# Two narrow projections computed with the weights stationary and turned back

**Profile.** The page is one execution under the profiler, slowest core; times in us unless marked ns, Lnnn a source line. Parts: engine busy times, 40 slices in busy tenths (PEclk is TensorE's granted clock), DMA queues, the critical chain, the costliest instruction groups (busy, mean ns, idle before and its releaser), DMA issues.

```text
span 1552.7 us, 18335 instructions
## 1 busy us (share of the span) xinstructions
PE 1478.7 (95%) x6972; PEld 1080.8 (70%) x6972; DVE 925.3 (60%) x1148; ACT 794.7 (51%) x967; POOL 39.2 (3%) x51
## 2 busy tenths in 40 slices
PE   7989999999999999899999899998999999999977
PEld 6877888887788888678853588733788435886335
DVE  6776545545679786489920599500998206995015
ACT  5475444445566654568720488501787105874015
POOL 0000000000000450000000000000000000000000
PEclk9989999999999999889999999999999999999998
DMA  8415555544444411299989999999999999999991
GB/s 325 150 55 194 172 190 190 173 160 171 171 157 163 177 55 55 103 420 421 416 344 420 420 420 420 415 417 420 420 419 421 399 421 419 421 420 410 419 410 44
DMA packets 66142, 458.58 MB, mean 295 GB/s; under 512 B 8192, under 2 KB 8960, under 8 KB 11392
## 3 DMA queue, kind: packets, MB, share of 16 engines
q1 hardware_dynamic: 64752, 452.27, 73.0%
q0 software_dynamic: 1008, 4.19, 0.7%
q10 hardware_dynamic: 288, 0.87, 0.2%
HBM read 456.26 MB, written 1.05 MB: 295 GB/s over the span
## 4 chain that ended last, share of the span: by engine, by line
PE 79%; DMA 10%; DVE 5%; ACT 4%; issue 2%; SPq 0%; ACTq 0%; DVEq 0%
PE ps L2090 20%; PE ps L2092 20%; PE ps L2091 20%; DMA raw<-in_experts_dram 8%; PE ps L2653 8%; PE ps L2677 3%; DMA raw<-in_panels_dram 1%; PE ps L2336 1%; DVE wlo L1312 1%; PE ps L2072 1%; PE ps L2580 1%; DMA h<-in_x_dram 1%; PE ps L2505 0%; ACT whi L695 0%; DVE cv L1668 0%
## 5 line engine op out<-in xcount | busy, mean ns | idle before, releaser
L1312 DVE TENSOR_TENSOR wlo<-raw,whi 128x1024 fp32r<-128x1024 f32 (+2 forms) x187 | 223.4, 1212 | 170.8 <-ACT whi L695 169.2
L695 ACT ACTIVATE whi<-raw 128x1024 fp32r<-128x1024 f32 (+2 forms) x187 | 192.3, 1040 | 169.3 <-PE ps L2092 163.1
L1903 DVE TENSOR_TENSOR wlo<-raw,whi 128x1024 fp32r<-128x1024 f32 x192 | 228.8, 1223 | 55.4 <-ACT whi L1101 50.2
L1101 ACT ACTIVATE whi<-raw 128x1024 fp32r<-128x1024 f32 x192 | 200.5, 1060 | 59.1 <-PE ps L2092 36.1
L2090 PE MATMUL ps<-whi,xe_hi 128*128 128x512 f32 x448 | 177.6, 396 | 9.6 <-DVE wlo L1903 7.2
L2092 PE MATMUL ps<-whi,xe_lo 128*128 128x512 f32 x448 | 176.3, 393 | 0.0
L2091 PE MATMUL ps<-wlo,xe_hi 128*128 128x512 f32 x448 | 176.0, 393 | 0.0
L2090 PE MATMUL ps<-whi,xT_hi 128*128 128x512 f32 (+2 forms) x352 | 140.4, 399 | 5.6 <-DVE wlo L1312 2.3
L1957 DVE TENSOR_TENSOR act_e<-sg_e,ps 128x512 f32<-128x512 f32 (+1 forms) x16 | 9.9, 622 | 222.9 <-PE ps L2653 222.9
L2092 PE MATMUL ps<-whi,xT_lo 128*128 128x512 f32 (+2 forms) x352 | 137.9, 392 | 0.0
L2091 PE MATMUL ps<-wlo,xT_hi 128*128 128x512 f32 (+2 forms) x352 | 137.7, 391 | 0.0
(11 more groups left out here) (433 smaller groups left out, 2647.9 us busy)
## 6 DMA issues: line engine op xcount, KB each, us to landing
raw<-in_experts_dram SPq DMA_DIRECT2D x168, 1024.0 KB, 17.0
raw<-in_panels_dram SPq DMA_DIRECT2D x90, 1024.0 KB, 4.9
in_end<-in_experts_dram SPq DMA_DIRECT2D x28, 1024.0 KB, 17.9
in_xT_lo<-in_experts_dram SPq DMA_DIRECT2D x28, 1024.0 KB, 18.2
in_act<-in_experts_dram SPq DMA_DIRECT2D x28, 1024.0 KB, 17.8
hn<-in_experts_dram SPq DMA_DIRECT2D x28, 1024.0 KB, 17.2
in_pT<-in_experts_dram SPq DMA_DIRECT2D x28, 1024.0 KB, 17.1
in_aT_lo<-in_experts_dram SPq DMA_DIRECT2D x28, 1024.0 KB, 17.4
```

What stands on the lines that cost most here:

```text
L695: a.activation(whi[:, q % SPL, 0:n, 0:width], raw[:, ring(starts, i) % RAW, k:k + n, 0:width], ACT.Copy).then_inc(hi_done, 1)
L1101: a.activation(whi[:, q % SPL, :, :], panel[:, k:k + HK, :], ACT.Copy).then_inc(s.hi_done, 1)
L1312: v.tensor_tensor(wlo[:, q % SPL, 0:n, 0:width], raw[:, ring(starts, i) % RAW, k:k + n, 0:width], whi[:, q % SPL, 0:n, 0:width], ALU.subtr ...
L1903: v.tensor_tensor(wlo[:, q % SPL, :, :], panel[:, k:k + HK, :], whi[:, q % SPL, :, :], ALU.subtract).then_inc(s.lo_done, 1)
```

**Timings so far.**

| | before |
|---|---|
| median of three runs | 1550.96 us (1550.92 to 1554.3) |
| the profiled execution | 1554.58 us, span 1552.7 us |
| TensorE products busy | 1478.7 us, 95% |
| VectorE busy | 925.3 us, 60% |
| ScalarE busy | 794.7 us, 51% |
| mean granted TensorE clock | 0.978 |
| HBM read | 456.26 MB, mean 295 GB/s |

**Task.**

```python
SEQ, D_MODEL = 256, 1024

def even_layer(h, ...):
    u = rmsnorm(h, mix_norm) @ w_in          # columns q 512, k 128, v 128, qi 256, ki 64, wi 4, xg 512, xr 512
    q, k, v, qi, ki, wi, xg, xr = _split(u, ...)
    ...
    o_a = dsa_mixer(q, k, v, qi, ki, wi)     # the indexer scores keys with qi, ki, wi
    o_b = rglru_mixer(xg, xr, ...)
    h = h + jnp.concatenate([o_a, o_b], axis=-1) @ w_out
    h = h + swiglu(rmsnorm(h, ffn_norm), ffn_wg, ffn_wu, ffn_wd)
    return ple_add(h, p_i, ple_proj, ple_gate_norm, ple_gate)

def ssd_mixer(hn, w_in, conv_w, conv_b, dt_bias, a_log, ...):
    z, xbc, dt = _split(hn @ w_in, (2048, 3072, 32))
    xbc = jax.nn.silu(causal_dwconv(xbc, conv_w, conv_b))
    xs, bm, cm = _split(xbc, (2048, 512, 512))
    dt = jax.nn.softplus(dt + dt_bias)
    a_neg = -jnp.exp(a_log)
    y = ssd_chunked(xs, dt, a_neg, bm, cm)
    ...
    return y @ w_out

# odd_layer: ssd_mixer, then the best 2 of 8 SwiGLU experts for each token, then ple_add; rmsnorm at the end
```

**Patch.** Both narrow chunks swap their sides. The weights (68 or 32 columns) become the stationary side and all 256 tokens the moving side, so one product covers both token tiles: 24 matmuls a chunk in place of 48, and the sum lies turned in PSUM (columns of the projection on partitions). ScalarE copies it to SBUF without the row scale, two small products with the identity turn it back, one for each token tile, and ScalarE evacuates those with the row scale as before. The turning back of `ki_wi` stands between the two panels of `kv_qi`, that of `dt` in the middle of the first panel of `C`. The steps of `dt` on ScalarE and VectorE follow later for that, with the fourth half of `C` split by VectorE ahead of them, the exponential of `a_log` ahead of the evacuation, and one semaphore in place of three.

```diff
--- before.py
+++ after.py
@@ -72,6 +72,7 @@
         self.last = first + self.panels - 1
 
 
+NARROW_OF = {"ki_wi": NARROW, "dt": SH}
 LARGE, PAIRED = 4, 4
 LINE = "BSBSBSBS"
 RANK = [(LINE[:m].count("B") if kind == "B" else LARGE + LINE[:m].count("S")) for m, kind in enumerate(LINE)]
@@ -471,7 +472,8 @@
         fw_ps, fw_sb = sem("fw_ps"), sem("fw_sb")
         cv_raw, cv_done = sem("cv_raw"), sem("cv_done")
         bk_ps, bk_sb = sem("bk_ps"), sem("bk_sb")
-        dt_abs, dt_exp, dt_ln, dt_da = sem("dt_abs"), sem("dt_exp"), sem("dt_ln"), sem("dt_da")
+        narrow_sb, narrow_ps = sem("narrow_sb"), sem("narrow_ps")
+        dt_steps, dt_da = sem("dt_steps"), sem("dt_da")
         cum_ps, cum_sb, cum_exp = sem("cum_ps"), sem("cum_sb"), sem("cum_exp")
         cumT_part = sem("cumT_part")
         picked = sem("picked")
@@ -500,6 +502,14 @@
             c = ordered[number]
             return (chunk_act if c.evac == "act" else chunk_dve,
                     sum(o.evac == c.evac for o in ordered[:number + 1]))
+
+        def turned_back(name):
+
+            c = chunks[name]
+            return ps[:, c.banks + 1, 0:NT * NARROW_OF[name]].rearrange("p (t c) -> p t c", t=NT)
+
+        def narrow_T(name):
+            return (xc[0:NARROW, 0, :] if name == "ki_wi" else cumT_rest[0:SH, :])
 
         def expert_slot(m, n):
 
@@ -755,7 +765,14 @@
                 normed(u[:, :, b:b + chunks[name].width], taken(name), ACT.Copy, 0).then_inc(chunk_act, 1)
                 splits(ends[chunks[name].last] + SPL)
 
-            project("ki_wi")
+            def narrow_out(name):
+                c = chunks[name]
+                splits(ends[c.last] + LAG)
+                a.wait_ge(half_used, ends[c.last])
+                a.activation(narrow_T(name), ps[0:NARROW_OF[name], c.banks, 0:SEQ], ACT.Copy).then_inc(narrow_sb, 1)
+
+            narrow_out("ki_wi")
+            splits(ends[chunks["ki_wi"].last] + SPL)
 
             for i in range(2):
                 a.wait_ge(tp_ps, GROUP["ple"] + i + 1)
@@ -782,6 +799,8 @@
                     ps[:, 5:7, :].rearrange("p b (h k) -> p (b h) k", h=2)
                 a.activation(relu[:, :, 0:keys], src, ACT.Relu, scale=HD ** -0.5).then_inc(ix_relu, 1)
 
+            a.wait_ge(narrow_ps, 1)
+            normed(u[:, :, U_KI:U_KI + NARROW], turned_back("ki_wi"), ACT.Copy, 0).then_inc(chunk_act, 1)
             project("kv_qi")
             a.wait_ge(setup, 5)
             a.activation(c8[:, 3, :], c8[:, 2, :], ACT.Ln).then_inc(setup, 1)
@@ -945,13 +964,15 @@
                 normed(hn[:, :, (q % 2) * WC:(q % 2 + 1) * WC], src, ACT.Copy, 3).then_inc(chunk_act, 1)
 
             stage_in(0, "B")
-            normed(dts[:, 0], taken("dt"), ACT.Copy, 3).then_inc(chunk_act, 1)
+            narrow_out("dt")
+            a.activation(dts[:, 5, 0, :], par("a_log"), ACT.Exp).then_inc(dt_steps, 1)
             splits(ends[chunks["dt"].last] + SPL)
-            a.wait_ge(dt_abs, 1)
-            a.activation(dts[:, 2, :, :], dts[:, 1, :, :], ACT.Exp, scale=-1.0).then_inc(dt_exp, 1)
-            a.activation(dts[:, 5, 0, :], par("a_log"), ACT.Exp).then_inc(dt_exp, 1)
-            a.wait_ge(dt_ln, 1)
-            a.activation(dts[:, 3, :, :], dts[:, 1, :, :], ACT.Ln).then_inc(dt_ln, 1)
+            a.wait_ge(narrow_ps, 2)
+            normed(dts[:, 0], turned_back("dt"), ACT.Copy, 3).then_inc(chunk_act, 1)
+            a.wait_ge(dt_steps, 2)
+            a.activation(dts[:, 2, :, :], dts[:, 1, :, :], ACT.Exp, scale=-1.0).then_inc(dt_steps, 1)
+            a.wait_ge(dt_steps, 4)
+            a.activation(dts[:, 3, :, :], dts[:, 1, :, :], ACT.Ln).then_inc(dt_steps, 1)
 
             def forward_out(q):
                 a.wait_ge(fw_ps, q + 1)
@@ -1625,17 +1646,16 @@
             factor(3)
             turn_lo(3, 1)
             c = chunks["dt"]
-            splits(ends[c.last] + LAG)
+            splits(ends[c.last] + SPL)
             v.memset(pre[:, :, :, 0:3], 0.0)
             v.wait_ge(*evacuated(c.number))
             raw_dt, d1, d2, d3, d4, d5 = (dts[:, i, :, :] for i in range(6))
             step(v.tensor_tensor(raw_dt, raw_dt, par("dt_bias").unsqueeze(1).to_broadcast([P, NT, SH]), ALU.add))
             step(v.tensor_scalar(d3, raw_dt, -1.0, None, ALU.mult))
-            v.tensor_tensor(d1, raw_dt, d3, ALU.max).then_inc(dt_abs, 1)
-            v.wait_ge(dt_abs, 1)
-            v.wait_ge(dt_exp, 1)
-            v.tensor_scalar(d1, d2, 1.0, None, ALU.add).then_inc(dt_ln, 1)
-            v.wait_ge(dt_ln, 2)
+            v.tensor_tensor(d1, raw_dt, d3, ALU.max).then_inc(dt_steps, 1)
+            v.wait_ge(dt_steps, 3)
+            v.tensor_scalar(d1, d2, 1.0, None, ALU.add).then_inc(dt_steps, 1)
+            v.wait_ge(dt_steps, 5)
             step(v.tensor_scalar(d4, d1, -1.0, 1e-30, ALU.add, ALU.max))
             step(v.reciprocal(d4, d4))
             step(v.tensor_tensor(d3, d3, d2, ALU.mult))
@@ -1645,7 +1665,6 @@
             step(v.tensor_tensor(d3, d3, d4, ALU.add))
             step(v.tensor_scalar(raw_dt, raw_dt, 0.0, None, ALU.max))
             step(v.tensor_tensor(raw_dt, raw_dt, d3, ALU.add))
-            v.wait_ge(dt_exp, 2)
             step(v.tensor_scalar(dts[:, 5, 0, :], dts[:, 5, 0, :], -1.0, None, ALU.mult))
             step(v.tensor_tensor(d1, raw_dt, dts[:, 5, 0, :].unsqueeze(1).to_broadcast([P, NT, SH]), ALU.mult))
             v.tensor_copy(da3[:, :, :, :], d1.unsqueeze(2).to_broadcast([P, NT, 3, SH])).then_inc(dt_da, 1)
@@ -2115,7 +2134,7 @@
                     if k % HK == HK - 1 or k == n - 1:
                         ins.then_inc(s.half_used, 1)
 
-            def chunk(name, left=left_xT, between=None, midway=None):
+            def chunk(name, left=left_xT, between=None, midway=None, first=None):
 
                 c = chunks[name]
                 if c.number >= 2:
@@ -2127,7 +2146,23 @@
                     k = min(KS, c.ksubs - n * KS)
                     outs = [ps[:, c.banks + t, 0:c.width] for t in range(NT)]
                     panel_mm(dense, None, ends[i] - -(-k // HK), outs, left, n * KS, k, c.width, n == 0,
-                             n == c.panels - 1, midway if n == c.panels - 1 else None)
+                             n == c.panels - 1, first if n == 0 else midway if n == c.panels - 1 else None)
+
+            def across(name, k, right, last):
+
+                out = ps[0:NARROW_OF[name], chunks[name].banks, 0:SEQ]
+                high, low = (x[:, k, :] for x in in_xT)
+                pe.matmul(out, right[0], high, start=(k == 0), stop=False)
+                pe.matmul(out, right[1], high, start=False, stop=False)
+                return pe.matmul(out, right[0], low, start=False, stop=last)
+
+            def turn_back(name):
+                n = NARROW_OF[name]
+                pe.wait_ge(narrow_sb, list(NARROW_OF).index(name) + 1)
+                for t in range(NT):
+                    ins = pe.matmul(turned_back(name)[:, t, :], narrow_T(name)[:, tok(t)], ident[0:n, 0:n], start=True,
+                                    stop=True)
+                ins.then_inc(narrow_ps, 1)
 
             def blocks(ap, n):
                 return [ap[:, k * P:(k + 1) * P] for k in range(n)]
@@ -2175,23 +2210,20 @@
 
             def narrow_chunk():
 
-                c = chunks["ki_wi"]
                 pe.wait_ge(lo_done, 1)
                 for k in range(DM // P):
                     if k == KS:
                         parts_ready(0, 1)
                     row, at = divmod(k, DM // P // HK)
                     cols = slice(at * NARROW, (at + 1) * NARROW)
-                    for t in range(NT):
-                        ins = three(ps[:, c.banks + t, 0:NARROW], left_xT(k, t), (whi[:, 0, row, cols], wlo[:, 0, row, cols]),
-                                    k == 0, k == DM // P - 1)
+                    ins = across("ki_wi", k, (whi[:, 0, row, cols], wlo[:, 0, row, cols]), k == DM // P - 1)
                 ins.then_inc(half_used, 1)
 
             narrow_chunk()
             pe.wait_ge(p_in, 32)
             for i in range(2):
                 turn(GROUP["ple"] + i, [pin[:, i * NT + t, k * P:(k + 1) * P] for t in range(NT) for k in range(PLE // P)])
-            chunk("kv_qi")
+            chunk("kv_qi", between={1: lambda: turn_back("ki_wi")})
             chunk("xr")
             pe.wait_ge(roped, 1)
             pe.wait_ge(tp_lo, GROUP["ple"] + 2)
@@ -2437,9 +2469,23 @@
                 parts_ready(3, 1)
 
             chunk("B", between={1: second_half})
-            chunk("dt")
+
+
+            def dt_chunk():
+                c = chunks["dt"]
+                pe.wait_ge(*evacuated(c.before))
+                for k in range(DM // P):
+                    q = ends[c.first] - KS // HK + k // HK
+                    if k % HK == 0:
+                        pe.wait_ge(lo_done, q + 1)
+                    cols = (q % SPL, k % HK, slice(0, SH))
+                    ins = across("dt", k, (whi[:, *cols], wlo[:, *cols]), k == DM // P - 1)
```

(6 more changed lines are left out.)

**Outcome.** The edit saved 0.56% of the run time.

Seven executions of the changed kernel have a median of 1544.67 us (1542.38 to 1547.35), seven of the kernel before 1551.71 us (1548.89 to 1556.72). The ratio is 0.9944, with a 95% interval of 0.993 to 0.9957: 8.7 us less (6.7 to 10.9); the two medians by themselves lie 7.0 us apart, inside that interval. The forecast was 1543.5 us in a range of 1539.5 to 1548.5.

What follows compares the result with a forecast made beforehand. TensorE was taken as the limit where the change acts. 6.0 us from dt plus 2 us from ki_wi, less 0.5 us for waits, made 7.5 us: 1543.5 us predicted, range 1539.5 to 1548.5.

Steps and rivals of the forecast that it cites:

- the part of ki_wi: Start of layer 0: chunk falls from 7.1 to 2.7 us, transposes start 2.4 us earlier; counted as 2 us.
- the part of dt: dt into C: C starts 3.6 us earlier, full clock gives 2.7 us, turning back costs 0.3 us; sum 6.0 us.
- the reason given for the clock: Around dt and C: half clock should vanish because TensorE streams without pause, worth 2.7 us.
- the pause for `p`: Behind ki_wi: transposes wait for p, landing at 17.4 us; may keep half clock, so 2 us counted, not 2.4.
- C's first weights: Behind dt: ready only at about 423.4 us, as ScalarE evacuates B first; so C starts 3.6 us earlier.
- the turn back, sized 0.3 us: Within C: two products that turn dt's result back, a cost of 0.3 us.
- The dt chain: Beside C: starts later but ends near 433.3 us, before C's end near 434.5.
- The 0.5 us taken off for waits in the attention part: Ahead of the expert routing: a deduction of 0.5 us from the gain for waits in attention.
- The strongest way to no gain: Both chunks: clock follows array filling; dt gives 2 us, ki_wi 1, late dt steps cost 1: 1549; "same" had 0.20.

**Why the prediction was right.**

The forecast was 7.5 us less than the 1551 us of before; the ratio of 0.9944 is 8.7 us less (6.7 to 10.9). The mechanism, a clock that no longer falls and chunks that get shorter, is what the runs show. That the number came so close is in part luck, since misses cancelled: the part of ki_wi was sized too small, the part of dt too large, and the reason given for the clock did not hold.

**The main cause is TensorE's clock, and only then the shorter chunks.** In the old form the products of 68 or 32 columns start 0.111 us apart, and 2.4 to 3.5 us into such a chunk the granted clock fell from 1.0 to 0.5 (2.4 to 1.2 GHz); in one trace the products of 68 columns lay 0.213 us apart from the first one on. The low clock lasted beyond the chunk: C's 48 products took 13.6 us where 48 at 0.227 us take 10.9. After the change both places run at full clock. To separate the two effects, each new product was issued twice. There were 48 products again, 5.65 us of them for dt, no shorter than 48 narrow ones at full clock (5.3 us), and the clock still held: the stretch from dt's first product to C's end took 17.35 us, against a mean of 20.6 in three traces with the old form (21.10, 19.52, 21.14) and 15.7 in the new one. So 3.2 of 4.9 us there come without any shortening of the chunk. At the start, kv_qi's first product came at 19.3 us with the doubled products, at 18.5 with the swap, and at 22.6 in the mean of four traces with the old form (21.46, 22.47, 24.80, 21.80): 3.3 of 4.1 us. Both places together, the clock is about 6.5 of the 9.0 us, or about 5.8 of 8.3 without the slowest start of 24.80 us; the doubled kernel was traced once.

The whole kernel agrees: doubled, it kept 6.2 us (4.2 to 8.4). So does the granted clock of all executions. Its mean is 0.9785 in 27 executions of the kernel before, 0.9824 in ten with the doubled products and 0.9826 in seven of the changed kernel. At half clock half of the time is lost, so 1 minus the mean, times the time, estimates what low clock costs: 33.4, 27.2 and 26.9 us. By this estimate, which the spread of the executions leaves uncertain by 2 to 3 us, the clock is worth 6.5 us in the change and 6.2 with the doubled products.

**The clock held, but not for the reason given.** The prediction said that the half clock around dt should vanish "since the engine streams without pause". The old form streamed without pause too: from 419.5 to 422.4 us TensorE was busy for 2.90 of 2.90 us, and then its clock fell. In the changed kernel it paused for 1.0 us ahead of C and for 1.8 us ahead of the transposes of `p`, and the clock stayed high. What in the old form brings the clock down stays open. 128 stationary columns alone don't, as C's own products of 128 by 512 columns ran at 1.00. But the swap changes both sides at once, from 128 stationary and 32 or 68 moving columns to 32 or 68 stationary and 128 or 256 moving, and no run has few columns on both sides.

**The step on ki_wi was sized too small: 2 us, where 2.9 us lay between the two traces and 4.1 us is the mean.** The prediction let the pause for `p` keep the half clock, so that the 2.4 us by which the transposes start earlier would be eaten in part. The pause came as forecast (1.8 us, until 17.70), but the clock was high on both sides of it. The printed values are 1.00:

```profile
12.80:16.20 3.40, 3.01 (x24) 2.78 (x24) 3.28 (x4) 2.20 (x3) 0.00 (x0) 1.00 1.01 398
16.20:19.80 3.60, 2.10 (x14) 1.89 (x15) 2.26 (x4) 3.36 (x4) 0.00 (x0) 1.00 1.06 440
```

These are stretches of the changed kernel. At the start a printed 1.00 is not enough, since one trace with the old form printed it over products 0.213 us apart. Here the durations bear it out: the products lie 0.117 us apart (the forecast had 0.113), and the eight transposes behind the pause took 1.10 us, not 1.97. More important, a single trace understates what the old form costs. In four traces of programs with the old form of this chunk, its 48 products took 7.1, 8.0, 10.2 and 7.4 us, and one program gave both 10.2 and 7.4. In all four kernels with the weights stationary, kv_qi began between 18.47 and 19.34 us. The swap of the 68 columns alone made the kernel 5.9 us faster (3.7 to 8.1).

Two things lie behind kv_qi's start, and the forecast for ki_wi named neither. The turn back of ki_wi costs about 0.45 us between the panels of kv_qi (0.36 us between two products, and the next one 0.09 us longer). And in the old form kv_qi's own first products still met the half clock: they started up to 0.57 us apart, not 0.227. The second outweighs the first. The 48th product of kv_qi started at 32.97 us before and at 29.79 after, 3.2 us earlier; in the mean of the traces it was 34.3 and 29.7, 4.6 us earlier, and 30.6 with the doubled products.

**The step on dt was right in its parts and a little too large: 6.0 us, where the two traces have 5.4 and the traces together average 4.9.** C's first weights were late by 1.0 us, where the forecast had 1.2. The missing part is for the most part the turn back, sized 0.3 us: two float32 products appear as four matmuls and leave 0.64 us between two products of C, and the first product behind them takes 0.11 us longer than the others. The dt chain was said to end before C does, and it did: VectorE wrote the last of it at 431.6, C ended at 433.3.

**How much of dt's part reaches the end stays partly open.** With the 32 columns alone swapped, this stretch took 15.75 us in both traces, but the whole kernel was only 2.5 us faster (0 to 4.8); the local gain of about 5 us lies just outside the interval. Behind C, the same code up to the first product that puts an expert's rows back took from 352.1 to 357.0 us over eight traces, a spread as large as the gain. It goes with the clock: the mean granted clock from 440 to 790 us was 0.97 in the two shortest (352.1 and 353.8) and 0.95 in the three longest (356.8 to 357.0). Why it is low more often in one execution than in another isn't shown, and no trace shows a wait that would swallow the dt gain.

**The 0.5 us taken off for waits in the attention part wasn't needed.** The product with the key mask moved from 78.7 to 75.6 us, 3.1 us earlier, after a start of kv_qi that was 2.9 us earlier. By dt only 1.9 us of it was left in this pair of traces, with a low clock just ahead of dt in the changed kernel. That is chance too: from kv_qi's first product to dt's took 398.5 us in the mean of the four kernels with the 68 columns swapped and 398.4 in the four traces without. For the same reason, the 12.7 us between the two profiled spans isn't the size of the change: 7.3 us of it had accrued at the end of C (433.34 against 440.64), and the rest in stretches that the change doesn't touch.

**The strongest way to no gain was refuted.** It held that the clock goes by how much of the array is filled, so that 32 or 68 stationary columns would still pull it down. With 32 stationary columns the clock was 1.00 with 24 products of 256 columns, with 48 of them, and with 48 of 128 columns.
